# Products of the last output moved among attention steps, a norm moved inside a projection, latent inputs reordered

### What is the reference?

```python
# mLSTM output: four heads of 512, each RMS-normed over its own width
return _head_rms_norm(hsum, norm_g) @ w_out

# MLA inputs: two low-rank projections with an RMS norm between their halves
q = (_rms_norm(h @ w_dq, q_norm) @ w_uq).reshape(B, T, A_HEADS, A_DNOPE + A_DROPE)
ckv, k_rope = jnp.split(h @ w_dkv, [A_KVLORA], axis=-1)
kv = (_rms_norm(ckv, kv_norm) @ w_ukv).reshape(B, T, A_HEADS, A_DNOPE + A_DV)
# q_rope and k_rope of the latent tokens are rotated, then softmax(q k) v per head

# second block, last layer: y has c's eight heads and then d's
y = jnp.concatenate([y_c, y_d], axis=-1)
x = x + jnp.einsum('bse,ed->bsd', y, w_out[layer])
```

### Which lines change?

Three places. In the mLSTM, the sum of squares and the spread for the last head no longer stand before the output projection `mo` but inside its first column block, ahead of the products of input chunks 10 and 12 (of 16). In the MLA inputs, the key norm runs between the column blocks of `dq` and the query norm between those of `uk`; `uq` comes before `uv`; the rotation of the key stands inside `uq` and those of the queries after the four steps of `uv`; four groups of `pe_busy` (48 matmuls) are gone. In the last layer, the halves of the output product that take the heads with sinks (d, input chunks 4 to 7) are issued for the first two column blocks among the last steps of attention c, and the halves for c follow after its end; blocks 2 and 3 come after that in the same two halves.

```diff
--- before.py
+++ after.py
@@ -1210,8 +1210,6 @@
                 pe_mix(e, h)
                 if h:
                     pe_spread(e, h - 1, TT)
-            pe_head_squares(e, 3)
-            pe_spread(e, 3, TT)
 
         def pe_weighed(h):
             for z in range(2):
@@ -1427,84 +1425,106 @@
             wait_emptied(e, ("rope", i))
             e.tensor_tensor(x, x, RSM[:, 0:TC], ALU.add).then_inc(s["rope_done"], 1)
 
         def pe_mla_inputs(e):
+            def key_norm(m):
+                if m == 0:
+                    for c in range(2):
+                        pe_squares(e, CKV_RMS, c, SQM[:, c, :], TT)
+                elif m == 1:
+                    pe_spread(e, CKV_RMS, TT)
+            def query_norm(m):
+                if m == 0:
+                    for c in range(3):
+                        pe_squares(e, DQ_RMS, c, SQM[:, c, 0:TC], TC)
+                elif m == 4:
+                    pe_spread(e, DQ_RMS, TC)
+            def rotate_key(m):
+                if m == 2:
+                    wait_emptied(e, ("dkv", 2))
+                    pe_rope(e, 0, KR[:, LAT])
+            def rotate_query(m):
+                if m == 0:
+                    wait_emptied(e, ("uq", 11))
+                pe_rope(e, 1 + m, QR[:, m, :])
             pe_fm(e, "dkv", I["a_w_dkv"][0], 8, CKV, lambda k: Hh[:, k, :], lambda k: Hl[:, k, :], TT, ready=pe_modulated(e, 2))
-            pe_fm(e, "dq", I["a_w_dq"][0], 8, cols(0, 3), lambda k: Hh[:, k, LAT], lambda k: Hl[:, k, LAT], TC)
-            for c in range(2):
-                pe_squares(e, CKV_RMS, c, SQM[:, c, :], TT)
-            pe_busy(e, 10)
-            pe_spread(e, CKV_RMS, TT)
-            pe_busy(e, 12)
-            for c in range(3):
-                pe_squares(e, DQ_RMS, c, SQM[:, c, 0:TC], TC)
-            pe_busy(e, 10)
-            pe_spread(e, DQ_RMS, TC)
+            pe_fm(e, "dq", I["a_w_dq"][0], 8, cols(0, 3), lambda k: Hh[:, k, LAT], lambda k: Hl[:, k, LAT], TC, after=key_norm)
             pe_fm(e, "uk", I["a_w_ukv"][0], 2, CUK, lambda k: CKh[:, k, :], lambda k: CKl[:, k, :], TT,
-                  ready=lambda k: e.wait_ge(s["ckv_lo"], k + 1))
-            pe_tm(e, "uv", I["a_w_ukv"][0], 2, CUV, lambda k: CKh[:, k, :], lambda k: CKl[:, k, :], 4)
-            wait_emptied(e, ("dkv", 2))
-            pe_rope(e, 0, KR[:, LAT])
+                  ready=lambda k: e.wait_ge(s["ckv_lo"], k + 1), after=query_norm)
             pe_fm(e, "uq", I["a_w_uq"][0], 3, CUQ, lambda k: DQh[:, k, :], lambda k: DQl[:, k, :], TC,
-                  ready=lambda k: e.wait_ge(s["dq_lo"], k + 1))
-            pe_busy(e, 16)
-            for i in range(4):
-                if i == 0:
-                    wait_emptied(e, ("uq", 11))
-                pe_rope(e, 1 + i, QR[:, i, :])
+                  ready=lambda k: e.wait_ge(s["dq_lo"], k + 1), after=rotate_key)
+            pe_tm(e, "uv", I["a_w_ukv"][0], 2, CUV, lambda k: CKh[:, k, :], lambda k: CKl[:, k, :], 4, after=rotate_query)
 
         def act_mla_inputs(e):
+            def key_norm(m):
+                if m == 0:
+                    act_sqrt(e, CKV_RMS, TT)
+                elif m == 1:
+                    act_spread(e, CKV_RMS, TT, RSM[:])
+                    for c in range(2):
+                        e.wait_ge(s["ckv_scaled"], c + 1)
+                        e.activation(CKh[:, c, :], CK[:, c, :], ACT.Copy).then_inc(s["ckv_hi"], 1)
+            def query_norm(m):
+                if m == 0:
+                    act_sqrt(e, DQ_RMS, TC)
+                elif m == 4:
+                    e.wait_ge(s["ckv_scaled"], 2)
+                    act_spread(e, DQ_RMS, TC, RSM[:, 0:TC])
+                    for c in range(3):
+                        e.wait_ge(s["dq_scaled"], c + 1)
+                        e.activation(DQh[:, c, :], DQ[:, c, :], ACT.Copy).then_inc(s["dq_hi"], 1)
             act_fm(e, "dkv", CKV, lambda m, ps: copies(e, "dkv", lambda m: CK[:, m, :] if m < 2 else KR[:])(m, ps[:]))
...
             act_table(e)
             for c in range(2):
                 wait_emptied(e, ("dkv", c))
                 act_square(e, CKV_RMS, c, SQM[:, c, :], CK[:, c, :])
...
+            act_fm(e, "dq", cols(0, 3), lambda m, ps: copies(e, "dq", lambda m: DQ[:, m, :])(m, ps[:, 0:TC]), after=key_norm)
             e.wait_ge(s["rms_pe"], rms_base(CKV_RMS + 1))
             for c in range(3):
                 wait_emptied(e, ("dq", c))
                 act_square(e, DQ_RMS, c, SQM[:, c, 0:TC], DQ[:, c, :])
...
+            act_fm(e, "uk", CUK, lambda m, ps: copies(e, "uk", lambda m: KN[:, m, :])(m, ps[:]), after=query_norm)
+            act_fm(e, "uq", CUQ, lambda m, ps: copies(e, "uq", lambda m: QN[:, m, :] if m < 8 else QR[:, m - 8, :])(m, ps[:, 0:TC]))
 
             def evac(m, j, ps):
                 empties(e.activation(V1[:, j, 256 * m:256 * m + 256], ps[:, 0:256], ACT.Copy), ("uv", m, j))
             act_tm(e, "uv", CUV, 4, evac)
...
 
         def dve_mla_inputs(e):
+            def key_norm(m):
+                if m == 0:
+                    dve_root(e, CKV_RMS, 256, TT)
+                elif m == 1:
+                    wait_emptied(e, ("rs", CKV_RMS))
+                    for c in range(2):
+                        scaled(e, CK[:, c, :], CK[:, c, :], pc("a_kv_norm", c), RSM[:]).then_inc(s["ckv_scaled"], 1)
+                    for c in range(2):
+                        e.wait_ge(s["ckv_hi"], c + 1)
+                        e.tensor_tensor(CKl[:, c, :], CK[:, c, :], CKh[:, c, :].bitcast(F32), ALU.subtract
+                                        ).then_inc(s["ckv_lo"], 1)
+            def query_norm(m):
+                if m == 0:
+                    dve_root(e, DQ_RMS, 384, TC)
+                elif m == 4:
+                    wait_emptied(e, ("rs", DQ_RMS))
+                    for c in range(3):
+                        scaled(e, DQ[:, c, :], DQ[:, c, :], pc("a_q_norm", c), RSM[:, 0:TC]).then_inc(s["dq_scaled"], 1)
+                    for c in range(3):
+                        e.wait_ge(s["dq_hi"], c + 1)
+                        e.tensor_tensor(DQl[:, c, :], DQ[:, c, :], DQh[:, c, :].bitcast(F32), ALU.subtract
+                                        ).then_inc(s["dq_lo"], 1)
             dve_fm(e, "dkv", CKV, None)
...
+            dve_fm(e, "dq", cols(0, 3), None, after=key_norm)
+            dve_fm(e, "uk", CUK, None, after=query_norm)
+            dve_fm(e, "uq", CUQ, None, after=lambda m: dve_rope(e, 0, KR[:, LAT]) if m == 2 else None)
+            dve_tm(e, "uv", CUV, 4, after=lambda m: dve_rope(e, 1 + m, QR[:, m, :]))
 
         AOh, AOl = T(A1, [P, 8, TC], F32R), T(A1 + 8192, [P, 8, TC], F32R)
         sm = A1 + 16384
@@ -1584,7 +1604,7 @@
                     empties(e.activation(AOt[h % 2][:], held(("av", h))[:, 0:TC], ACT.Copy), ("av", h))
                     wait_emptied(e, ("av", h))
                     e.activation(AOh[:, h, :], AOt[h % 2][:], ACT.Copy).then_inc(s["at_hi"], 1)
-            e.wait_ge(s["w_used"], wts.end(("uq", 11)))
+            e.wait_ge(s["w_used"], wts.end(("uv", 3)))
             units(16, None, soft, turn, mix)
 
         def dve_attention(e):
@@ -1645,8 +1665,16 @@
             pe_qk(e)
             pe_mlstm(e)
             wts.parts = SPLIT
+            def heads_ready(k):
+                if k == 10:
+                    pe_head_squares(e, 3)
+                elif k == 12:
+                    pe_spread(e, 3, TT)
+                e.wait_ge(s["hn_lo"], k + 1)
             pe_residual(e, 0, "mo", I["m_w_out"][0], 16, lambda k: HNh[k // 4][k % 4 // 2][:, k % 2, :], lambda k: HNl[:, k, :],
-                        TX, TT, ready=lambda k: e.wait_ge(s["hn_lo"], k + 1))
+                        TX, TT, ready=heads_ready)
             pe_layer_norm(e, 0, SQ1, TT)
             pe_ffn(e, 0, TT, Hh, Hl, UH, UL, TX)
             pe_layer_norm(e, 1, SQ1, TT)
@@ -2467,17 +2495,39 @@
             pe_side.queue += [both(pe_heads(e, "d"), pe_compressed_scores(e)), idle(1), pe_heads(e, "c")]
             pe_fm(e, "ozd", w, 8, cols(2584, 4), hb_hi, hb_lo, TC, beside=2)
             pe_fm(e, "ozc", w, 8, cols(1304, 4), hb_hi, hb_lo, TC, beside=5)
+            def out_half(m, first):
+                wh, wl = pe_block(e, ("oo", m), I["w_out_2"][1], 4 if first else 0, 4, COO[m])
+                for j in range(2):
+                    key, c = ("oo", m, j), slice(j * P, j * P + P)
+                    o = (pe_open(e, key) if first else held(key))[:, 0:256]
+                    for k in range(4):
+                        kk = 4 + k if first else k
+                        if m == 0 and j == 0:
+                            e.wait_ge(s["y_lo"], kk + 1 if first else 9 + kk)
+                        e.matmul(o, YH[:, kk, c], wh[:, k, :], start=first and k == 0, stop=False, skip_group_check=True)
+                        e.matmul(o, YL[:, kk, c], wh[:, k, :], start=False, stop=False, skip_group_check=True)
```

(54 more changed lines are left out.)

### Where does the old version spend its time?

The page is one execution under the profiler, slowest core; times in us unless marked ns, Lnnn a source line. Parts: engine busy times, 40 slices in busy tenths (PEclk is TensorE's granted clock), DMA queues, the critical chain, the costliest instruction groups (busy, mean ns, idle before and its releaser), DMA issues.

```text
span 2166.0 us, 29898 instructions
## 1 busy us (share of the span) xinstructions
PE 2005.3 (93%) x12467; PEld 1638.0 (76%) x12467; DVE 983.8 (45%) x1674; ACT 808.4 (37%) x1376; POOL 136.9 (6%) x237
## 2 busy tenths in 40 slices
PE   4999999999998878999999999999999996889898
PEld 2777799987775556878888887867899985678766
DVE  2325411233222674264444225344676469655663
ACT  1324322233222233153333214444554353555464
POOL 6210000000101100010000001000000000000000
PEclk7999999999999889999999999999999998889999
DMA  8665444544552102313332331232465653235311
GB/s 254 212 196 152 140 157 146 153 140 118 165 155 89 39 20 59 97 49 98 97 97 83 100 90 53 59 76 78 127 185 171 192 158 98 68 78 129 98 40 40
DMA packets 360358, 246.70 MB, mean 114 GB/s; under 512 B 28199, under 2 KB 344085, under 8 KB 360224
## 3 DMA queue, kind: packets, MB, share of 16 engines
q1 hardware_dynamic: 342288, 186.51, 29.9%
q0 software_dynamic: 17616, 58.09, 8.6%
q10 hardware_dynamic: 320, 0.20, 0.0%
HBM read 239.50 MB, written 5.24 MB: 113 GB/s over the span
## 4 chain that ended last, share of the span: by engine, by line
PE 80%; DVE 11%; ACT 5%; DMA 2%; issue 2%; POOL 0%; SPq 0%; ACTq 0%; DVEq 0%; POOLq 0%
PE bank L429 19%; PE bank L431 18%; PE bank L430 18%; PE bank L492 4%; PE bank L493 4%; PE bank L494 4%; PE bank L612 2%; PE bank L1154 2%; DVE t L1855 2%; PE bank L1034 1%; DVE t L391 1%; ACT t L1319 1%; DVE t L1910 1%; DMA t<-in_ada_w 1%; PE bank L1264 1%
## 5 line engine op out<-in xcount | busy, mean ns | idle before, releaser
L429 PE MATMUL bank<-t,t 128*128 128x512 f32 (+1 forms) x2308 | 812.2, 352 | 21.9 <-DVE t L676 9.7
L430 PE MATMUL bank<-t,t 128*128 128x512 f32 (+1 forms) x2308 | 786.3, 341 | 0.0
L431 PE MATMUL bank<-t,t 128*128 128x512 f32 (+1 forms) x2308 | 786.3, 341 | 0.0
L391 DVE TENSOR_TENSOR t<-t,t 128x1024 fp32r<-128x1024 f32 (+3 forms) x358 | 412.6, 1161 | 558.1 <-ACT t L382 557.8
L382 ACT ACTIVATE t<-t 128x1024 fp32r<-128x1024 f32 (+3 forms) x358 | 360.3, 1008 | 787.5 <-PE bank L431 578.5
L429 PEld LDWEIGHTS bank<-t,t 128*128 128x128 f32 x2308 | 441.6, 191 | 112.8 <-issue 53.4
L431 PEld LDWEIGHTS bank<-t,t 128*128 128x128 f32 x2308 | 441.7, 191 | 49.1
L430 PEld LDWEIGHTS bank<-t,t 128*128 128x128 f32 x2308 | 442.5, 192 | 48.0 <-issue 2.9
L492 PE MATMUL bank<-t,t 128*128 128x256 f32 (+1 forms) x672 | 196.4, 292 | 5.9 <-DVE t L771 4.0
L493 PE MATMUL bank<-t,t 128*128 128x256 f32 (+1 forms) x672 | 192.1, 286 | 0.0
L494 PE MATMUL bank<-t,t 128*128 128x256 f32 (+1 forms) x672 | 191.9, 286 | 0.0
(11 more groups left out here) (308 smaller groups left out, 1712.5 us busy)
## 6 DMA issues: line engine op xcount, KB each, us to landing
t<-in_ffn_w_in SPq DMA_DIRECT2D x88, 512.0 KB, 3.8
t<-in_ada_w POOLq DMA_DIRECT2D x80, 512.0 KB, 4.2
t<-in_m_w_v SPq DMA_DIRECT2D x32, 512.0 KB, 4.6
t<-in_m_w_qk SPq DMA_DIRECT2D x32, 512.0 KB, 4.9
t<-in_ffn_w_out SPq DMA_DIRECT2D x32, 512.0 KB, 3.9
t<-in_e_w_in SPq DMA_DIRECT2D x28, 512.0 KB, 3.8
t<-in_o_w_in SPq DMA_DIRECT2D x18, 512.0 KB, 4.0
t<-in_ada_w SPq DMA_DIRECT2D x16, 512.0 KB, 6.5
```

The lines of the kernel that those rows point to most:

```text
L391: e.tensor_tensor(wlo[wts.part[n]][:, 0:m], raw[wts.slot[n]][:, 0:m], whi[wts.part[n]][:, 0:m].bitcast(F32), ALU.subtract).then_inc(s["w_s ...
L429: e.matmul(o, wh[:, k, :], hi(kk), start=kk == 0, stop=False, skip_group_check=True)
L430: e.matmul(o, wh[:, k, :], lo(kk), start=False, stop=False, skip_group_check=True)
L431: t = e.matmul(o, wl[:, k, :], hi(kk), start=False, stop=kk == K - 1, skip_group_check=True)
```

### How fast was the old version?

| | |
|---|---|
| median of 3 runs | 2165.5 us (2164.33 to 2169.82) |
| the profiled execution | 2167.7 us, its span 2166.0 us |
| mean granted TensorE clock | 0.961 of full speed |
| TensorE matmuls busy | 2005.3 us, 93% of the span |
| VectorE, ScalarE busy | 983.8 us, 808.4 us |

### What happened to the run time?

The edit saved 1.1% of the run time.

The changed kernel takes 2142.31 us (median of 4 runs, 2142.00 to 2142.74) against 2167.66 us before in the same comparison: a ratio of 0.9885, 95% interval 0.9873 to 0.9898, or about 25 us less. Against the 25 runs of before taken later (median 2166.26 us, 2162.55 to 2172.76) it is 24 us. The span of the profiled execution fell from 2166.0 to 2140.2 us, the 48 filler matmuls, each recorded as two, are gone (12371 recorded TensorE matmuls instead of 12467), and the mean granted clock is 0.966 instead of 0.961.

A forecast was written before the change was run, and what follows sets the result against it. TensorE was taken to bound the kernel nearly everywhere, so its waits in three places count: latent inputs 11, last mLSTM head 3 and output 2 sum to 16 us, giving 2149.5 us, range 2142 to 2160.

The forecast's parts named there:

- the end of the latent inputs: Before attention: value product covers the 6.02 us output-weight transfer and four rotations; queues deliver as much as before; 2 us gained.
- The two norms: Latent inputs, 13.8 us gap: key norm under query down-projection, query norm under key up-projection; 9 us gained.
- the wait of 1.5 us that was booked for the key norm: Latent inputs: the key up-projection, which depends on the key norm, should still wait about 1.5 us.
- The sums and spreads: Latent inputs: the norms' short sums and spreads stay as TensorE work, about 3.5 us.
- The last mLSTM head: mLSTM output projection: 36 products, 8.2 us, no longer wait for the last norm; 5 us scaling and splitting exposed; gain 3.
- The output: Last layer: two moved halves, 5.8 us, partly fit TensorE's 7.5 us of idling in the last attention; gain 2 us.
- Half of the moved 5.8 us: Last attention: four steps take 1.4 us extra each, about half of which fits in TensorE's waits.
- The next weight block: Output product: the next weight block must also be split after attention, costing 1.2 us.
- The way to a slower kernel: Latent inputs, 1380 to 1427: without fillers TensorE's clock drops, moved products delay attention's chain; about 2175 us; slower 0.04.

### Why was the prediction right, and short by nine?

The change was forecast to take 16 us off a kernel of 2165.5 us, to 2149.5, with a range from 2142 to 2160. Timed side by side the change took off 25 us (2167.7 to 2142.3), or 24 against 25 later runs of the old kernel (median 2166.3). The 2142.3 us lie only 0.3 us inside the range, so that it held is partly luck. The main cause is the one that was named: TensorE waited in the latent inputs for chains over the other engines and for weights, and the change lays products over these waits. With this part alone the kernel took 2149.4 us instead of 2166.3, 16.8 of the 25 us. That it is not the leaving out of 48 filler matmuls was shown by taking these out of the old kernel and changing nothing else: it became 2.4 us slower. What was too small is mainly one term, the end of the latent inputs: booked with 2 us, it measured some 5.

- **The two norms, booked with 9 us: right.** With the norms moved under the projections and the old order kept behind them, the kernel took 8.7 us less. In the changed kernel the key up-projection starts 0.37 us after the last query product instead of 13.8, so the wait of 1.5 us that was booked for the key norm is not there. The sums and spreads, put at 3.5 us, came to 3.9: the key up-projection is 2.2 us longer for the query norm inside it (start to start of what follows, 13.85 us against 11.62), and from the first layer norm's first sum to the last query product it is 1.7 us more for the key norm inside the query down-projection.
- **The end of the latent inputs, booked with 2 us: too small, and the term that failed.** The step was that the queues have to deliver as much as before, so that the value product could hide little of the wait for the output weights. With the order alone changed, attention came 5.7 us nearer to the first layer norm, and the whole time fell by 9.2 us (interval 6.7 to 14.7). Between the profiles of before and after, the way from the end of the key up-projection to the first score shrank by 4.9 us, from 35.1 to 30.2. What the step left out is what waits behind the transfers. ScalarE works in program order; before, its roundings of three blocks of output weights (L382) stood between its copies of the last queries (L1412), held up by transfers for 1.9, 0.5 and 0.5 us, and the rotations need those copies. From 1416.69 to 1420.90 TensorE had only fillers. ScalarE before (start us, us, instruction, in brackets the wait and what ended it):

```profile
1415.91 1.06 ACT L382 ACTIVATE t<-t 128x1024 fp32r<-128x1024 f32 x1 [1.87 <-DMA t<-in_a_w_out]
1416.87 0.36 ACT L1412 ACTIVATE t<-bank 128x256 f32<-128x256 f32 x1
...
1420.48 0.36 ACT L1412 ACTIVATE t<-bank 128x256 f32<-128x256 f32 x1
```

After, copies of the values (L1496) stand around these roundings, the first score is a product of queries and keys alone, and TensorE is only in the second of the four value steps when the first output block arrives:

```profile
1394.06 1.21 ACT L1496 ACTIVATE t<-bank 128x256 f32<-128x256 f32 x4
1395.83 1.06 ACT L382 ACTIVATE t<-t 128x1024 fp32r<-128x1024 f32 x1 [0.57 <-DMA t<-in_a_w_out]
1397.36 1.21 ACT L1496 ACTIVATE t<-bank 128x256 f32<-128x256 f32 x4 [0.46 <-PE bank L494]
```

Before, 10.2 us lay between the end of the last projection's products and the first score: the transfer, ScalarE's rounding of that block ahead of its copy of the last queries, four rotations and a wait for them. After, it is 2.7 us; of the difference, 2.7 us are given back inside the two projections, with waits and rotations. Nor did the queues before deliver all that they could: from 1395 to 1428 they moved 4.95 MB, and 6.01 MB in the 33 us that answer to it after (1375 to 1408), which hold eight blocks of value weights more:

```profile
DMA packets 11429, 4.95 MB, mean 150 GB/s; under 512 B 3376, under 2 KB 11426, under 8 KB 11426
DMA packets 13619, 6.01 MB, mean 182 GB/s; under 512 B 3504, under 2 KB 13616, under 8 KB 13616
```

The six requests for output weights go out over 13.0 us instead of 9.0, and the blocks land in 5.2 us (median) instead of 6.0. How much of the gain is the order of ScalarE's copies and how much the longer steps above the transfers was not separated by a run.

- **The last mLSTM head, booked with 3 us: right.** Alone it brought 3.7 us; the stage 2.6 us in that profile and 4.3 in that of the full change, with equal waits of 1.2 and 4.1 us. The estimate was products worth 8.2 us that now cover the norm, less 5 us of scaling and splitting that are exposed. The exposed wait was the 4.1; over all, TensorE's waits fell by 2.4 us, from 4.9 and 2.8 to 1.2 and 4.1. The difference between the two profiles goes with the granted clock of the products behind the wait, 0.52 in the one and 0.80 in the other.
- **The output, booked with 2 us: right in kind, 1 us short, and partly by luck.** Alone it brought 2.9 us. Two sizes were off, in opposite directions. Half of the moved 5.8 us was thought to delay the attention; it was 0.5 to 0.8. The next weight block was thought to cost 1.2 us; the wait was 2.7, since the last head's gating, copy and remainder stand ahead of the split. What the sum did not have is the clock: without the moved products it was 0.80 over the last 12.6 us of the attention and then 0.65 over 2.4 us of the output product, an estimated 0.8 us (2.4 x 0.35) in the latter; with them it was 1.00.
- **The way to a slower kernel, that the clock falls without the fillers, is real but does not act here.** In the old kernel without fillers the clock fell to 0.50 from 1372 to 1384 and attention started 5.2 us later. In the changed kernel products stand where the fillers stood, and the clock is 1.00 from 1340 to 1414:

```profile
1362.00:1376.00 14.00, 13.44 (x67) 9.80 (x66) 8.73 (x23) 10.24 (x26) 0.00 (x0) 1.00 0.27 73
1376.00:1404.00 28.00, 27.05 (x216) 26.39 (x215) 14.94 (x28) 17.73 (x42) 0.00 (x0) 1.00 0.73 195
```

- **Some 3.5 us of the difference between the two profiled executions lie in code that the change doesn't touch.** Most of them lie at two places where TensorE waits and then runs on at one clock or the other. Of before, the stretch from 460 to 470, and the end of MLA attention:

```profile
460.00:470.00 10.00, 6.86 (x35) 5.28 (x34) 5.79 (x10) 8.56 (x18) 0.53 (x1) 0.83 0.28 87
1479.00:1483.00 4.00, 3.50 (x12) 2.53 (x10) 0.68 (x3) 1.83 (x6) 0.00 (x0) 0.64 0.00 0
```

In the changed kernel both stretches were granted 1.00; by the starts of the same instructions the first is worth 1.5 us, and eight products of the second took 3.58 us before and 1.89 after. The stretch from attention to the last layer norm of the first block is 299.2 us in this execution of before and 297.2 to 298.0 us in seven others, of the changed kernel and of its parts, among them some that contain all of the old code there; and the last mixing product of the mLSTM, behind the same instructions in all eight, starts between 814.8 and 818.6. So these 3.5 us belong to the executions and not to the change. They do not fill the gap in the medians: the three parts timed alone sum to 23.4 us (16.8, 2.9 and 3.7), the whole change to 24 or 25, a difference well inside their intervals.

The old kernel's times spread over 10 us (2162.55 to 2172.76 in 25), the changed one's over 0.7 (in 4). The spread goes with the clock: the mean granted clock was 0.964 in the three fastest of the 25 runs (up to 2163.44 us) and 0.958 or 0.959 in the three slowest (from 2170.35). With the latent inputs alone changed the times spread over 0.3 us (in 4), with any other part alone over 4.6 to 11.0. Why the clock fell in one run and not in another stays open.

### What carries over to other kernels?

A norm between two projections need not be a pause: laid between the column blocks of the projections before and behind it, its chain over three engines costs TensorE little more than the sums and spreads; here 8.7 of some 13.8 us were saved. Let the stage in which large weight blocks arrive end with long steps, and look at what stands behind the rounding of these blocks in the engine's program order, and at how much the queues moved there, before writing that they are the limit; the order alone was worth 5.7 us in the stage. The fillers that stood in waits cost nothing here, and taking them out without putting work there made the kernel 2.4 us slower, with a lower clock; with real products in their place they could go.

### What did the hardware show that was not expected?

- The granted clock after a wait changes what a move is worth. Before, TensorE waited 4.9 and 2.8 us for the mLSTM norm and its granted clock was 0.51 from 823 to 830; the same eight spread matmuls that took 1.13 us after took 2.05 there. At 0.50 the products of 512 columns followed each other every 0.43 us, which is the level of 1.2 GHz, at 1.00 every 0.23, the level of 2.4 GHz.
- The lapse is not the same from run to run: the same instructions, with the same 3.1 us wait before them, were granted 0.83 in one execution from 460 to 470 and 1.00 in another. The Trainium skill says in "TensorE: Matmul & The Clock Gate" (Part 1: The HAM clock gate) that the throttled state is the default, which activity releases, and that the number of slow matmuls differs between runs of one kernel; the traces agree on the latter, with the 0.83 and the 1.00.
- Blocks of the output weights, 512 KB each, landed in 6.0 us (median) before, 6.1 with the norms moved alone, 4.6 with the order alone changed and 5.2 in the changed kernel; the chain held 6.02 us of it before, 6.96 with the norms alone and nothing in the other two. So the order of the work around a burst of transfers changed both how long a block took and whether the chain saw it.
